# Expert lists of an MoE layer: from the twentieth on copied from a table in DRAM

### What is the reference?

```python
_, idx = lax.top_k(masked, TOP_K)                      # 8 of 64 experts for each of 384 tokens
w = jnp.take_along_axis(scores, idx, axis=-1)
w = w / jnp.sum(w, axis=-1, keepdims=True) * ROUTED_SCALE
gates = jnp.sum(jax.nn.one_hot(idx, N_EXPERTS, dtype=jnp.float32) * w[..., None], axis=1)
hid = jax.nn.silu(jnp.einsum('td,edf->tef', t, exp_w_gate)) * jnp.einsum('td,edf->tef', t, exp_w_up)
hid = hid * gates[:, :, None].astype(hid.dtype)
routed = jnp.einsum('tef,efd->td', hid, exp_w_down)    # gate, up: 1024 x 256, down: 256 x 1024, each expert
```

### What was edited?

Rounds 0 to 18 make their lists as before. For later rounds every token computes, once, at which row of a DRAM table each of its 8 entries belongs (`entry_rows`) and, two a round in rounds 2 to 13, the entry's gate (`entry_gates`), and GpSimd sends the entries of 128 tokens at a time with an indirect DMA (`write_lists`, 24 in all). The table is filled with ones at the start of the kernel, read back whole in round 14 (`listed`), and from round 19 on `list_of` copies its values from it in place of a bank; `onehot` and `token_list` stop there. In all engines two blocks of 8 rounds are written out ahead of the loop in place of one. The load of `fgr` moves to the last block, as its memory holds `listed`. Two semaphores of an earlier stage are merged into one (not shown).

```diff
--- before.py
+++ after.py
@@ -48,6 +48,10 @@
 NRAW, NHL = 4, 3
 UNROLL = 8
 NO_TOKEN = 4096
+KEY = 2048
+BLOCKS = 2
+ON_TENSOR = BLOCKS * UNROLL + 3
+FIRST_SENT = 2
 TAIL_SUMS = 4 * NT + 4
 
 
...
@@ -70,6 +74,8 @@
     parts["cos"] = np.cos(ang).transpose(1, 0, 2).reshape(P, 32)
     parts["sin"] = np.sin(ang).transpose(1, 0, 2).reshape(P, 32)
     parts["token"] = i[:, None] + P * np.arange(NT)[None, :]
+    parts["key"] = np.broadcast_to(KEY * (NE - np.arange(NE))[None, :], (P, NE))
+    parts["dest"] = (TOPK * parts["token"][:, :, None] + np.arange(TOPK)).reshape(P, NT * TOPK)
     at, n = {}, 0
     for k, v in parts.items():
         at[k] = (n, n + v.shape[1])
...
@@ -275,6 +281,15 @@
         ixt = sb("ixt", [P, UNROLL, 2], R + 8.25, I32)
         token_i = sb("token_i", [P, 1], A + 5.9375, I32)
         gsl = sb("gsl", [P, UNROLL], R + 8.375)
+        listed = sb("listed", [P, NJ, 4], A + 105)
+        entry = sb("entry", [P, NT, TOPK, 4], A + 7.25)
+        entry_row = sb("entry_row", [P, NT, TOPK], A + 7.625, I32)
+        keys = sb("keys", [P, NT, NE], A + 105)
+        gates = sb("gates", [P, NT, NE], A + 105.75)
+        key_gate = sb("key_gate", [P, 8, NE], A + 106.5)
+        key8 = sb("key8", [P, NT, TOPK], A + 108.5)
+        key_i, key_p, key_q, key_r = (sb(f"key_{n}", [P, NT, TOPK], R + 15.125 + 0.125 * i, I32)
+                                      for i, n in enumerate("ipqr"))
         sg = sb("sg", [P, FF], R + 9)
         hd = [sb(f"hd{i}", [P, FF], R + 10 + i) for i in range(2)]
         hdh = [sb(f"hdh{i}", [P, FF], R + 12 + i, F32R) for i in range(2)]
...
@@ -299,6 +314,7 @@
         x1_d = dram("x1_d", [P, NT, D])
         mod_d = dram("mod_d", [2, 4 * D])
         y_d = dram("y_d", [T * TOPK, D])
+        lists_d = dram("lists_d", [P * NJ, 4])
 
         def conv_slot(k):
 
...
@@ -320,6 +336,7 @@
         cosv = cst_of("cos").rearrange("p (t a f) -> p t a f", t=2, a=2)
         sinv = cst_of("sin").rearrange("p (t a f) -> p t a f", t=2, a=2)
         token = cst_of("token")
+        key_of, dest = cst_of("key"), cst_of("dest").rearrange("p (t s) -> p t s", t=NT)
         V_G1, V_CB, V_LG, V_LB, V_QG, V_C = 0, 8, 16, 24, 32, 35
 
 
...
@@ -357,6 +374,7 @@
         mod_rows_out, g1_in, a2_in, b2_in = (sem(n) for n in ("mod_rows_out", "g1_in", "a2_in", "b2_in"))
         x1_done, h2_done = sem("x1_done"), sem("h2_done")
         x1_out = sem("x1_out")
+        entry_done, lists_out = sem("entry_done"), sem("lists_out")
         h2d_out = sem("h2d_out")
         h2g_done, h2T_done = sem("h2g_done"), sem("h2T_done")
         wr_in, shw_in = sem("wr_in"), [sem(f"shw_in{h}") for h in range(2)]
...
@@ -466,9 +484,10 @@
 
             eng.wait_ge(rtab_done, 1)
             last = rounds_of(eng)
-            for k in range(UNROLL):
-                step(0, k)
-            with eng.Fori(1, last) as i:
+            for i in range(BLOCKS):
+                for k in range(UNROLL):
+                    step(i, k)
+            with eng.Fori(BLOCKS, last) as i:
                 for k in range(UNROLL):
                     step(i, k)
             for k in range(UNROLL + 3):
...
@@ -726,6 +745,9 @@
         @block.gpsimd
         def _(pool):
             pool.memset(zb[:, :, :], 0.0).then_inc(zeros_done, 1)
+            pool.wait_ge(con_in, 16)
+            pool.dma_start(lists_d.rearrange("(q a) v -> q (a v)", q=P).rearrange("q (b n) -> q b n", n=P),
+                           ones.unsqueeze(1).to_broadcast([P, NJ * 4 // P, P])).then_inc(lists_out, 16)
 
             pool.wait_ge(latn_done, 2 * NT)
             pool.dma_start(new_ckv[0, 0], lat[:, 0, QL:QL + KVL]).then_inc(cks_out, 16)
...
@@ -788,12 +810,26 @@
                                         bounds_check=TOPK * T - 1, oob_is_err=False).then_inc(
                                             (scattered_last if last else scattered)[k % 2], 16)
 
+            def write_lists(first):
+
+                for n in (first, first + 1):
+                    t, u = n // TOPK, n % TOPK
+                    pool.wait_ge(entry_done, n + 1)
+                    pool.indirect_dma_start(lists_d, bass.IndirectOffsetOnAxis(ap=entry_row[:, t, u:u + 1], axis=0),
+                                            entry[:, t, u, :], None,
+                                            bounds_check=P * NJ - 1, oob_is_err=False).then_inc(lists_out, 16)
+
             def step(i, k, left=99):
                 j = i * UNROLL + k
                 if left > 3:
                     gather(i, k + 3)
                 if from_step(j, 3):
                     scatter(i, k - 3, last=left <= -1)
+                if isinstance(j, int) and FIRST_SENT <= j < FIRST_SENT + 12:
+                    write_lists(2 * (j - FIRST_SENT))
+                if isinstance(j, int) and j == FIRST_SENT + 12:
+                    pool.wait_ge(lists_out, 16 * (NT * TOPK + 1))
+                    pool.dma_start(listed[:, :, :], lists_d.rearrange("(q j) v -> q j v", q=P)).then_inc(lists_out, 16)
 
             pool.wait_ge(x1_out, 48)
             pool.wait_ge(h2d_out, 16 * NT)
...
@@ -1127,6 +1163,11 @@
                     down_hi(i, k - 1, last=True)
                 if from_step(j, 3):
                     rows_out(i, k - 3, last=left <= -1)
+                if left == 3:
+                    listed_all = value(act, i * UNROLL + UNROLL)
+                    act.wait_ge(rtab_done, 1)
+                    act.wait_ge(list_done, listed_all)
+                    act.dma_start(fgr[:, :], final_g.rearrange("(a n) -> a n", a=1).partition_broadcast(P)).then_inc(tail_in, 16)
                 if left == 1:
                     down_hi(i, k, last=True)
                 if left > 1:
...
@@ -1161,8 +1202,6 @@
             shared_turned(1)
             turn_hi(0, 0)
             shared_act(2)
-            act.wait_ge(x1_out, 48)
-            act.dma_start(fgr[:, :], final_g.rearrange("(a n) -> a n", a=1).partition_broadcast(P)).then_inc(tail_in, 16)
             in_order(act, step)
 
 
...
@@ -1556,11 +1595,17 @@
                 j = i * UNROLL + k
                 if isinstance(j, int) and j < 2:
                     p = got(dve, ("list", j))
-                else:
+                elif isinstance(j, int) and j < ON_TENSOR:
                     dve.wait_ge(list_filled, j - 1)
                     p = psum[5]
                 if from_step(j, UNROLL):
                     dve.wait_ge(scattered[k % 2], uses(i, k - UNROLL) * 16)
+                if not isinstance(j, int) or j >= ON_TENSOR:
+                    dve.wait_ge(lists_out, 16 * (NT * TOPK + 2))
+                    dve.tensor_copy(ixt[:, k % UNROLL, :], listed[:, bass.ds(j, 1), 0:2].rearrange("p a v -> p (a v)").bitcast(I32))
+                    dve.tensor_copy(gsl[:, k % UNROLL:k % UNROLL + 1],
+                                    listed[:, bass.ds(j, 1), 2:3].rearrange("p a v -> p (a v)")).then_inc(list_done, 1)
+                    return
                 dve.tensor_scalar(ixt[:, k % UNROLL, :], p[:, 0:2], float(NO_TOKEN), None, ALU.add)
                 dve.tensor_reduce(gsl[:, k % UNROLL:k % UNROLL + 1], p[:, 2:4], AX, ALU.add).then_inc(list_done, 1)
 
...
@@ -1608,6 +1653,42 @@
                                          scalar=gsl[:, k % UNROLL:k % UNROLL + 1], in1=sg[:, :],
                                          op0=ALU.mult, op1=ALU.mult).then_inc(hd_done, 1)
 
+            def entry_rows():
+
+                first = pos3[:, :, 0:NE]
+                dve.wait_ge(x1_out, 48)
+                dve.tensor_tensor(gates[:, :, :], vals[:, :, 2, :].bitcast(F32), vals[:, :, 3, :].bitcast(F32), ALU.add)
+                link(dve, "v", dve.scalar_tensor_tensor(out=keys[:, :, :], in0=first, scalar=512.0,
+                                                        in1=key_of.unsqueeze(1).to_broadcast([P, NT, NE]),
+                                                        op0=ALU.is_lt, op1=ALU.mult))
+                link(dve, "v", dve.tensor_tensor(keys[:, :, :], keys[:, :, :], first, ALU.add))
+                for t in range(NT):
+                    ins = dve.max(key8[:, t, :], keys[:, t, :])
+                dve.tensor_copy(entry[:, :, :, 0].bitcast(I32), token.unsqueeze(2).to_broadcast([P, NT, TOPK]))
+                for v in (1, 3):
+                    dve.tensor_copy(entry[:, :, :, v].bitcast(I32), dest)
+                link(dve, "v", ins)
+                link(dve, "v", dve.tensor_copy(key_i[:, :, :], key8[:, :, :]))
+                dve.tensor_scalar(key_p[:, :, :], key_i[:, :, :], 7, 4, ALU.bitwise_and, ALU.logical_shift_left)
+                dve.tensor_scalar(key_r[:, :, :], key_i[:, :, :], 1, NE * 3, ALU.logical_shift_right, ALU.bitwise_and)
+                link(dve, "v", dve.tensor_scalar(key_q[:, :, :], key_i[:, :, :], 3, 15, ALU.logical_shift_right, ALU.bitwise_and))
+                link(dve, "v", dve.tensor_tensor(key_p[:, :, :], key_p[:, :, :], key_q[:, :, :], ALU.add))
```

(39 more changed lines are left out.)

### What did one profiled run look like?

The page is one execution under the profiler, slowest core; times in us unless marked ns, Lnnn a source line. Parts: engine busy times, 40 slices in busy tenths (PEclk is TensorE's granted clock), DMA queues, the critical chain, the costliest instruction groups (busy, mean ns, idle before and its releaser), DMA issues.

```text
span 1180.8 us, 16797 instructions
## 1 busy us (share of the span) xinstructions
PE 1130.6 (96%) x5641; PEld 921.2 (78%) x5641; DVE 1029.9 (87%) x1378; ACT 801.3 (68%) x996; POOL 241.5 (20%) x184
## 2 busy tenths in 40 slices
PE   4999999998999999989999999999999999999995
PEld 1699999864557798658888888888888888888862
DVE  4769999989996565769999999999999999999976
ACT  6543232777873642648888888888888888888832
POOL 1000000001113001212523223333233323232210
PEclk9999999998999989999999999999999999999998
DMA  9673446635447227858999999999999999999994
GB/s 347 187 183 107 141 150 169 180 119 173 160 131 227 76 92 260 324 227 319 382 370 373 368 381 367 378 362 354 348 352 356 367 357 376 363 378 361 355 415 176
DMA packets 123036, 328.06 MB, mean 278 GB/s; under 512 B 28281, under 2 KB 69848, under 8 KB 98152
## 3 DMA queue, kind: packets, MB, share of 16 engines
q1 hardware_dynamic: 98368, 289.34, 66.7%
q0 software_dynamic: 21648, 33.80, 8.5%
q10 hardware_dynamic: 2968, 4.26, 1.0%
HBM read 326.66 MB, written 41.66 MB: 312 GB/s over the span
## 4 chain that ended last, share of the span: by engine, by line
PE 86%; DVE 5%; ACT 4%; DMA 3%; issue 1%; SPq 0%; POOLq 0%; ACTq 0%; DVEq 0%
PE bank L1755 22%; PE bank L1757 22%; PE bank L1756 22%; PE bank L1765 8%; PE bank L1950 2%; ACT hi L819 2%; PE bank L1938 2%; PE bank L2081 1%; DMA raw<-in_mod_w_dram 1%; DVE lo L1194 1%; PE bank L1771 1%; PE bank L1772 1%; PE bank L2200 1%; DMA xg<-h_d,ixt 1%; PE bank L2230 1%
## 5 line engine op out<-in xcount | busy, mean ns | idle before, releaser
L1463 DVE TENSOR_TENSOR lgu<-raw,hgu 128x2048 fp32r<-128x2048 f32 x128 | 292.1, 2282 | 2.3 <-ACT hgu L1072 2.3
L1072 ACT ACTIVATE hgu<-raw 128x2048 fp32r<-128x2048 f32 x128 | 245.2, 1916 | 0.0
L1755 PE MATMUL bank<-hgu,xgh 128*128 128x512 f32 x512 | 206.6, 404 | 0.4 <-issue 0.3
L1757 PE MATMUL bank<-hgu,xgl 128*128 128x512 f32 x512 | 201.4, 393 | 0.0
L1756 PE MATMUL bank<-lgu,xgh 128*128 128x512 f32 x512 | 199.7, 390 | 0.0
L1592 DVE TENSOR_TENSOR lo<-raw,hi 128x2048 fp32r<-128x2048 f32 x64 | 147.6, 2306 | 25.7 <-ACT hi L1081 21.5
L1194 DVE TENSOR_TENSOR lo<-raw,hi 128x2048 fp32r<-128x2048 f32 (+2 forms) x57 | 125.6, 2207 | 29.6 <-ACT hi L819 29.6
L777 POOL DMA_INDIRECT xg<-h_d,ixt x64 | 66.3, 1036 | 391.2 <-DVE gsl L1565 367.6
L786 POOL DMA_INDIRECT y_d<-ys,ixt x62 | 130.2, 2100 | 48.3 <-ACT ys L1114 28.6
L1292 DVE SCALAR_TENSOR_TENSOR zb<-zb,cwt 128x400 f32<-128x400 f32 x240 | 135.6, 630 | 0.6
L1081 ACT ACTIVATE hi<-raw 128x2048 fp32r<-128x2048 f32 x64 | 122.9, 1921 | 14.6 <-DMA raw<-in_exp_w_down_dram 14.4
(11 more groups left out here) (312 smaller groups left out, 2085.7 us busy)
## 6 DMA issues: line engine op xcount, KB each, us to landing
raw<-in_exp_w_gate_dram SPq DMA_DIRECT2D x64, 1024.0 KB
raw<-in_exp_w_up_dram SPq DMA_DIRECT2D x64, 1024.0 KB
raw<-in_exp_w_down_dram SPq DMA_DIRECT2D x64, 1024.0 KB
raw<-in_mod_w_dram SPq DMA_DIRECT2D x20, 1024.0 KB, 5.2
raw<-in_w_in_dram SPq DMA_DIRECT2D x16, 512.0 KB, 5.3
raw<-in_w_in_dram SPq DMA_DIRECT2D x8, 1024.0 KB, 5.3
mraw<-in_mod_w_dram SPq DMA_DIRECT2D x4, 1024.0 KB, 15.7
raw<-in_w_o_attn_dram SPq DMA_DIRECT2D x4, 1024.0 KB, 5.0
```

The lines of the kernel that those rows point to most:

```text
L1072: act.activation(hgu[k % 2][:, :, w, :], src, ACT.Copy).then_inc(ghi_done, 1)
L1463: dve.tensor_tensor(lgu[k % 2][:, :, w, :], src, hgu[k % 2][:, :, w, :].bitcast(F32), ALU.subtract).then_inc(glo_done, 1)
L1755: pe.matmul(out, ah, bh, start=first, stop=False)
L1757: return pe.matmul(out, al, bh, start=False, stop=last)
```

### What were the times without the change?

| | |
|---|---|
| device time, median of 3 | 1182.12 us (1181.52 to 1184.41) |
| the profiled execution | 1182.67 us, span 1180.8 us |
| busy over the span: PE, DVE, ACT, POOL | 96%, 87%, 68%, 20% |
| `lgu` subtractions (L1463) from 700 to 1100 us | 84, two a round: 42 rounds; mean 2282 ns |
| `oh` comparison (L1552), same stretch | 41, mean 547 ns |
| `ixt`, `gsl` copies (L1564, L1565), same stretch | 42 each, mean 151 and 148 ns |
| list matmuls (L2081), same stretch | 126, three a round |
| gather (L777), scatter (L786) on POOL, same stretch | 42, mean 1013 ns; 41, mean 2055 ns |
| POOL waiting for `gsl` ahead of a gather, 530 to 1150 us | 359.4 us in 58 waits |
| granted TensorE clock | 0.987 |

### Faster or slower?

Change in run time: +2.5%.

The changed kernel takes 1211.36 us (median of 4 runs, 1207.42 to 1216.82) against 1181.82 us for the kernel before in the same comparison: a ratio of 1.0248, 95% interval 1.0221 to 1.0275. It is 29.5 us slower, where 1175.5 us was forecast.

What follows compares the result with a forecast made beforehand. The prediction took TensorE, busy 100 of 100 us in the expert stage, to bound the kernel. Its terms, -11 + 0.4 + 1.5 + 3.5 = -5.6 us, were rounded to a forecast of 1175.5 us, range 1167 to 1185.

Steps and rivals of the forecast that it cites:

- the DMA engines need 0.95 x 9.52 = 9.0 us a round: Rounds 19 to 63: DMA needs 9.0 us against about 9.27 for a round without its list, so most gain stays.
- A list takes 0.25 us out of TensorE's stream: Expert stage, rounds 19 to 63: TensorE loses a list of 0.25 us in each of 45 rounds, 11 us won.
- The written-out rounds take 9.13 us and the looped ones 9.52: VectorE, first rounds: the difference is what a loop costs, so rounds 8 to 15 could win up to 0.39 us each.
- Two masked sums at 0.15 us each: VectorE, rounds 2 to 13: two added sums a round, estimated at 0.15 us each from the smallest rows there.
- a prologue of +1.5: New prologue on VectorE: some twenty short operations, about 4 us against an idle wait of 2.64 us, +1.5 us.
- +3.5 for the sends and the table: DMA side: +3 us for the 24 sends and +0.5 us for filling and reading the table.
- The early rounds were put at +0.4: VectorE, rounds 2 to 15: cost of masked sums less the gain from written-out rounds, together about +0.4 us.
- The sends were put at 3072 packets: 24 sends add 3072 packets of 16 bytes, 74 ns of an engine each, at most 14 us over 16 engines.
- The way named for a slower end: Small writes hold up weight loads in full (14 us), late rounds stay near 9.4 us: 1192 us; slower by over 0.3%: 0.17.

### Why was the prediction wrong?

**The main cause was not in the prediction at all: the table puts a list's rows on other partitions than the lists of TensorE do.** The prediction took the gathers and scatters of rounds 19 to 63 to be what they were. But the table's row number is computed with partition = 16 (p mod 8) + p/8 for position p, while the lists of TensorE come out at 8 (p mod 16) + p/16. With the arrangement of TensorE's lists put back into the table (two masks and two shifts, nothing else) the changed kernel went from 1211.4 to 1182.3 us; with the changed kernel's arrangement given to the kernel before by one row of constants, and nothing else, it went from 1182.8 to 1213.7 us. What fits the times of four arrangements is that four neighbouring partitions and the four that lie 32 above them share one DMA engine. A typical list of 48 rows then lies on eight engines with six rows each before, and in the changed places four engines have eight rows; over the 64 lists the fullest group holds 7.56 rows in the mean, against 6.14 before. The DMA packets bear it out: exactly four were under way at once for 2.9% of the time from 700 to 1100 us in the changed kernel, 0.1% before. A busy DMA engine moved 24.3 GB/s (370 GB/s over 16 engines, 0.95 busy), so a row (4 KB gathered, 4 KB scattered) takes an estimated 0.34 us of it, and 1.42 rows more over 64 rounds are an estimated 31 us; for the 45 rounds that the changed kernel takes from its table the counts are 7.42 and 5.73, an estimated 26 us, where the trace has 23 for 43 of them. ScalarE waited 83.2 us for the down weights between 700 and 1100 us, 4.9 before, and a round took 10.16 us in place of 9.63.

**The failed step: the DMA engines need 0.95 x 9.52 = 9.0 us a round, a round without its list is about 9.27, so most of the gain should stay.** The 0.95 is the mean of 16 engines, and the mean said nothing of the fullest one, with which the last byte of a load comes. That one had little room left: with one row of constants changed, so that positions lie in a row, the fullest group went from 6.14 to 6.81 rows and the kernel before from 1184.2 to 1200.9 us; an arrangement with 3.45 rows changed nothing, as TensorE set the pace. Even with the old arrangement the step did not hold: as soon as TensorE was relieved of the lists, the down weights led the chain again from 1000 to 1100 us (61.4% of it). The 9.52 was too short besides, as 42 whole rounds were counted in 400 us that hold 41.5; a round lasted 9.63. The mean share hid this even in the slow kernels: it fell to 0.90 to 0.92 there, as most engines now waited for a few. The diff held the cause in plain sight. `slot` and `key_p` are two formulas that should be inverse to each other and are the same one, and the prediction did not compare them.

**A list takes 0.25 us out of TensorE's stream, 45 x 0.25 = 11 us: right in kind, not collected.** With the old arrangement put back in the changed kernel, rounds at TensorE's pace last 9.36 us, against 9.67 before, so a list was worth 0.31 us. But an unbroken run of such rounds came only from 30 to 46; elsewhere the down weights again landed too late (33.9 us of waiting from 700 to 1100 us). Rounds 19 to 62 won 0.11 us each (9.52 against 9.63), and between two kernels that differ only in where the later lists come from the gain was about 6 us (1182.3 against 1189.5 us; against before 0.9990 and 1.0042).

**The written-out rounds take 9.13 us and the looped ones 9.52, so rounds 8 to 15 win up to 0.39 each: wrong.** The two copies of a list on VectorE that stand 9.13 us apart were VectorE working off a backlog. TensorE's list matmuls are 9.67 us apart in the written-out rounds (555.58, 565.24) and in the loop (835.91, 845.58). Two blocks of rounds written out in the kernel before, and nothing else, gave 1182.6 us against 1182.8.

**Two masked sums at 0.15 us each, a prologue of +1.5, and +3.5 for the sends and the table: near in sum, by luck.** The early rounds were put at +0.4, so the net of all was +5.4; measured, with the lists left on TensorE and the old arrangement, it was 3.2 to 6.7 us. But the +0.4 holds some 3 us of gain from written-out rounds that do not exist; without them the costs were put at 8.6, and the terms did not come out one by one. The sums took 0.20 us each, with the read of the accumulator, and 0.41 a round. The prologue put off the list copy behind it by 1.4 us, as forecast (523.15 with the arrangement put back, 521.74 before), but not the rounds: round 1 started at 536.93 and 536.44 us in the two kernels that have it and the old arrangement, 536.59 before. The sends were put at 3072 packets; queue 0 has 960 more (22608 against 21648), fill and read back included, and its share of the engines is 8.6% with the arrangement put back and 8.5% before, about 1 us over 16 engines and near the rounding. What the sends alone cost in time stays open. The way named for a slower end (small writes hold up the weight loads in full, 1192 us) was not the one: with all sends in place and the old arrangement the time equalled that of before (1182.3 against 1182.8 us).

So the change would have been worth nothing measurable as meant (0.9990, 0.9974 to 1.0007), about 6 us won against 5 us spent, and the arrangement of the rows made it 29.5 us slower.

### What carries over to other kernels?

When a change makes an index in another way, write out where each row lands, old and new, and compare the two: an arrangement that the output can't show may decide how evenly the DMA engines are loaded. For gathers and scatters that skip rows, count the live rows for each group of partitions that shares an engine (here four neighbours and the four that lie 32 above), and look at the fullest, not at the mean DMA share of the page. And read a stage's pace from the engine that bounds it; another engine that is busy without a gap may be catching up.

### What did the runs show of the hardware?

- An indirect transfer of up to 128 rows was not spread evenly by the number of live rows: on which partitions they lay decided. Four arrangements of the same rows took 1182.2, 1184.2 (alike within the noise), 1200.9 and 1213.7 us. That is the order of the fullest group "four partitions and the four that lie 32 above", 3.45, 6.14, 6.81 and 7.56 rows, and not that of blocks of 8 neighbours. That such a group shares one DMA engine is inferred from this order and from the numbers of packets under way at once.
- A mean DMA share of 0.90 to 0.92 can go with rounds that wait for the DMA: with the crowded rows it was that, at 343 to 353 GB/s (700 to 1100 us), and with the same bytes less crowded 0.92 to 0.95, at 355 to 370 GB/s, TensorE setting the pace.
- The slack of the loads ended within less than one row a round: 6.14 rows in the fullest group cost nothing against 3.45, and 6.81 cost 16.7 us.
